# Output projection of a transformer layer: last chunk issued channel tile by channel tile, one PSUM bank for each tile

**Profiler page.** The page is one execution under the profiler, slowest core; times in us unless marked ns, Lnnn a source line. Parts: engine busy times, 40 slices in busy tenths (PEclk is TensorE's granted clock), DMA queues, the critical chain, the costliest instruction groups (busy, mean ns, idle before and its releaser), DMA issues.

```text
span 1577.1 us, 22355 instructions
## 1 busy us (share of the span) xinstructions
PE 1415.1 (90%) x9060; PEld 1010.4 (64%) x9060; DVE 689.9 (44%) x1069; ACT 401.8 (25%) x419; POOL 214.6 (14%) x92
## 2 busy tenths in 40 slices
PE   4788998669999999999999989977999998999896
PEld 1236777547888888999999979954444433434433
DVE  2647219466466445444334455656213313313315
ACT  0114225543443223332333332330101000000001
POOL 0003335335445551000000000000000000000000
PEclk7788999779999999999999999987999999999998
DMA  9984545345566336758567578522999999999993
GB/s 373 421 343 194 195 146 204 122 160 215 214 223 224 113 109 266 267 198 333 188 266 266 178 299 362 177 102 85 422 421 421 421 421 420 421 421 421 421 420 134
DMA packets 59565, 434.16 MB, mean 275 GB/s; under 512 B 6624, under 2 KB 6688, under 8 KB 7456
## 3 DMA queue, kind: packets, MB, share of 16 engines
q1 hardware_dynamic: 58176, 421.55, 67.6%
q10 hardware_dynamic: 1312, 11.50, 1.8%
HBM read 430.93 MB, written 2.10 MB: 275 GB/s over the span
## 4 chain that ended last, share of the span: by engine, by line
PE 75%; DVE 11%; DMA 8%; ACT 4%; issue 2%; ACTq 0%; SPq 0%; DVEq 0%
PE ps L381 73%; DMA ring<-w_exp 5%; DMA norm_x<-ctx_t 2%; DMA lru_m<-w_exp 2%; DVE arena L1263 1%; DVE norm_x L1145 1%; PE ps L401 1%; ACT arow L836 1%; DVE kvx L1606 1%; DVE arena L1251 0%; DVE arena L1248 0%; ACT arena L924 0%; DVE arena L1249 0%; DVE arena L1241 0%; PE ps L556 0%
## 5 line engine op out<-in xcount | busy, mean ns | idle before, releaser
L381 PE MATMUL ps<-norm_x_r,ring_r 128*128 128x256 f32 x1408 | 409.0, 290 | 13.6 <-DVE proj L1354 7.7
L381 PE MATMUL ps<-norm_x_r,arena_r 128*128 128x256 f32 (+1 forms) x1472 | 305.6, 288 | 0.0
L381 PEld LDWEIGHTS ps<-norm_x_r,ring_r 128*128 128x128 f32 x1408 | 274.2, 195 | 19.1 <-DVE proj L1354 9.7
L1395 DVE TENSOR_TENSOR ring_r<-ring,arena_r 128x2048 fp32r<-128x2048 f32 x68 | 155.8, 2292 | 221.8 <-ACT arena_r L994 191.4
L381 PEld LDWEIGHTS ps<-norm_x_r,arena_r 128*128 128x128 f32 x1472 | 241.8, 192 | 2.5
L994 ACT ACTIVATE arena_r<-ring 128x2048 fp32r<-128x2048 f32 x54 | 103.1, 1912 | 178.9 <-PE ps L381 178.9
L381 PE MATMUL ps<-ring,arena 128*64 128x512 f32 x512 | 116.0, 597 | 7.2 <-ACT arena L1073 4.6
L381 PE MATMUL ps<-arena_r,proj_r 128*128 128x256 f32 (+1 forms) x576 | 108.8, 297 | 4.8 <-DVE kvx L1606 4.8
L381 PE MATMUL ps<-ring,silu_c 128*32 128x512 f32 x768 | 93.0, 621 | 20.2 <-DMA ring<-w_ada 11.1
L381 PEld LDWEIGHTS ps<-arena_r,proj_r 128*128 128x128 f32 x576 | 86.2, 193 | 27.3 <-issue 19.5
L1097 POOL TENSOR_TENSOR ring_r<-ring,proj_r 128x1024 fp32r<-128x1024 f32 x24 | 60.3, 2533 | 217.9 <-ACT proj_r L888 153.0
(11 more groups left out here) (269 smaller groups left out, 2076.3 us busy)
## 6 DMA issues: line engine op xcount, KB each, us to landing
ring<-w_exp SPq DMA_DIRECT2D x128, 1024.0 KB, 21.2
ring<-w_ada SPq DMA_DIRECT2D x96, 1024.0 KB, 9.1
ring<-w_in SPq DMA_DIRECT2D x80, 1024.0 KB, 4.9
norm_x<-w_exp SPq DMA_DIRECT2D x32, 1024.0 KB, 19.7
ring<-w_br SPq DMA_DIRECT2D x16, 1024.0 KB, 4.8
ring<-w_out SPq DMA_DIRECT2D x16, 1024.0 KB, 6.5
con<-w_exp SPq DMA_DIRECT2D x16, 1024.0 KB, 20.3
lru_m<-w_exp SPq DMA_DIRECT2D x16, 1024.0 KB, 22.2
```

The costliest lines, as they stand in the source:

```text
L381: return pe.matmul(o, l, r, start=start, stop=stop, **kw)
L1395: dve.tensor_tensor(ring_r[:, slot], ring[:, slot], w_hi[i % 2], ALU.subtract).then_inc(split_lo, 1)
```

**Timings so far.**

| what | before |
|---|---|
| time, median of three runs | 1579.31 us |
| the profiled execution: its own time | 1578.92 us |
| the profiled execution: its span | 1577.1 us |
| PE busy | 1415.1 us (90%) |
| DVE busy | 689.9 us (44%) |
| ACT busy | 401.8 us (25%) |
| DMA mean rate over the span | 275 GB/s |
| chain that ended last | PE 75%, DVE 11%, DMA 8%, ACT 4%, issue 2% |

**Computes.**

```python
def rmsnorm(x, g):
    xf = x.astype(F32)
    y = xf * lax.rsqrt(jnp.mean(xf * xf, axis=-1, keepdims=True) + EPS)
    return (y * g.astype(F32)).astype(x.dtype)
...
    m = g[..., 0, :] * (o_att @ w_a) + g[..., 1, :] * (o_hy @ w_h) + g[..., 2, :] * (o_lru @ w_l)
    return m @ w_o
...
        x_lat = x_lat + ml[2] * merge_branches(o_att, o_hy, o_lru, gate_l, *br_p)
...
        fl = modulate(rmsnorm(x_lat, g_ffn[l]), ml[3], ml[4]).reshape(B * N, D)
        if last:
            x_lat = x_lat + ml[5] * moe_ffn(fl, *moe_p).reshape(B, N, D)
```

**Change tried.** The first three chunks of each panel keep their order but write each channel tile to a PSUM bank of its own; the panels use banks 0 to 3 and 4 to 7 in turn. In the fourth chunk (`columns_last`) the twelve products of one channel tile are issued together. TensorE raises the new semaphore `out_column` after each of the first three tiles and `ring_out` after the fourth. VectorE waits for each tile instead of for the whole panel.

```diff
+            def columns_last(bank, slot, first, hi, lo):
+
+                pe.wait_ge(split_lo, first + 1)
+                high, low = w_hi[slot % 2], ring_r[:, slot]
+                for c in range(4):
+                    o = PS[:, bank + c, 0:T]
+                    for k in range(4):
+                        kt = KT - 4 + k
+                        wh, wl = high[:, k, c * P:(c + 1) * P], low[:, k, c * P:(c + 1) * P]
+                        mm(o, wl, hi(kt), start=False, stop=False, skip_group_check=True)
+                        mm(o, wh, lo(kt), start=False, stop=False, skip_group_check=True)
+                        last = mm(o, wh, hi(kt), start=False, stop=k == 3, skip_group_check=True)
+                    last.then_inc(out_column if c < 3 else ring_out, 1)
+
-            def panel(bank, slot0, first, hi, lo, tiles=KT, ready=None, early=False, weave=None):
+            def panel(bank, slot0, first, hi, lo, tiles=KT, ready=None, early=False, weave=None, spread=False):
...
-                            o = PS[:, bank + c // 2, (c % 2) * T:(c % 2 + 1) * T]
+                            o = PS[:, bank + c, 0:T] if spread else PS[:, bank + c // 2, (c % 2) * T:(c % 2 + 1) * T]
...
-                            mm(o, wl, hi(kt), start=kt == 0 and c % 2 == 0, stop=False, skip_group_check=True)
+                            mm(o, wl, hi(kt), start=kt == 0 and (spread or c % 2 == 0), stop=False, skip_group_check=True)
...
-                    panel(2 * h, 4 * h, i * 8 + (52 + 4 * h), lambda kt: m_hi[:, kt, :], lambda kt: m_lo[:, kt, :],
-                                ready=lambda q: pe.wait_ge(operand_lo, 3 + q))
+                    hi, lo = lambda kt: m_hi[:, kt, :], lambda kt: m_lo[:, kt, :]
+                    panel(4 * h, 4 * h, i * 8 + (52 + 4 * h), hi, lo, KT - 4, ready=lambda q: pe.wait_ge(operand_lo, 3 + q), spread=True)
+                    pe.wait_ge(operand_lo, 6)
+                    columns_last(4 * h, 4 * h + 3, i * 8 + (52 + 4 * h + 3), hi, lo)
...
-                dve.wait_ge(ring_out, used(T_OUT, 4 * p + 4))
                 for c in range(4):
+                    if c < 3:
+                        dve.wait_ge(out_column, 3 * p + c + 1)
+                    else:
+                        dve.wait_ge(ring_out, used(T_OUT, 4 * p + 4))
                     kt = 4 * p + c
                     x = x_res[:, kt, :]
                     if c == 2 and p < 3:
                         split(52 + 4 * p + 5, 1, (4 * p + 5) % RING)
-                    ins = dve.scalar_tensor_tensor(out=x, in0=PS[:, 2 * (p % 2) + c // 2, (c % 2) * T:(c % 2 + 1) * T],
+                    ins = dve.scalar_tensor_tensor(out=x, in0=PS[:, 4 * (p % 2) + c, 0:T],
```

More of the change, by code:

```diff
@@ L258, in build @@
             early_split_hi early_split_lo both_high both_low latent_hi
-            split_hi split_lo operand_hi operand_lo gate_sig br_used summed merged out_used
+            split_hi split_lo operand_hi operand_lo gate_sig br_used summed merged out_column out_used
             sq2_ready norm2_mm norm2_root fl_scaled fl_ready ft_mm ft_copied tok_split
@@ L274, in build @@
          early_split_hi, early_split_lo, both_high, both_low, latent_hi,
-         split_hi, split_lo, operand_hi, operand_lo, gate_sig, br_used, summed, merged, out_used,
+         split_hi, split_lo, operand_hi, operand_lo, gate_sig, br_used, summed, merged, out_column, out_used,
          sq2_ready, norm2_mm, norm2_root, fl_scaled, fl_ready, ft_mm, ft_copied, tok_split,
```

**Forecast.** TensorE was taken to bound the output projection, with VectorE's work exposed only behind the fourth panel. The forecast was 1579.3 - 4.4 (shorter wait) - 0.2 (clock) = 1574.7 us, range 1572.4 to 1576.2 us.

**Outcome.** New time over old: 0.9969, so close to no change.

| what | before | after |
|---|---|---|
| time, median of ten runs each, same chips | 1578.86 us | 1574.27 us |
| range of the runs | 1578.40 to 1580.26 us | 1572.79 to 1575.67 us |
| span of the profiled execution | 1577.1 us | 1572.7 us |

The ratio is 0.9969 with a 95% interval of 0.9959 to 0.9979: 4.9 us faster (3.3 to 6.5 us), where the medians differ by 4.6 us.

What follows compares the result with a forecast made beforehand.

Steps and rivals of the forecast that it cites:

- VectorE's work behind the first three panels is hidden: Output projection: TensorE's 768 products run without a break for 94.35 us, so finishing tiles earlier in those panels buys nothing.
- The wait shrinks from 6.02 to 1.6 us: TensorE's pause behind the fourth panel: only the fourth tile, about 1.43 us, and a small copy remain; 4.4 us less.
- Twelve products in a row into one bank: Output projection: products stream at about 0.15 us, not 0.123, costing 5.2 us against 4.4 won; 1580 us; slower: 0.02.
- The clock may add a little: Behind the fourth panel: products summing `sqsum` may run at full clock, some 0.4 us; a second pause speaks against router gain.
- The gain should pass to the end unshrunk: After the projection: norm, router and experts wait for the sum, and expert transfers resume only as experts consume chunks.

**Why the prediction was right.**

**The cause.** The kernel became 4.9 us faster (3.3 to 6.5 us) because VectorE works on three of the last panel's four tiles while TensorE still computes. TensorE's pause behind that panel fell from 6.06 to 1.81 us. With VectorE's old wait for the whole panel put back, and the new order of products and the new banks kept, the kernel took 1578.7 us against 1578.8 us of the kernel before, and the pause was 6.04 us again. With the early start in the fourth panel alone it took 1573.6 us: all of the gain, and none of it from the first three panels.

**"VectorE's work behind the first three panels is hidden."** Right. In the kernel before, the 768 products of the four panels ran without a break for 94.35 us, and the run with the early start in the fourth panel alone was as fast as the full change.

**"The wait shrinks from 6.02 to 1.6 us."** Right in the mechanism, some 0.2 us too large in the size: 4.25 us were won where 4.4 were forecast. TensorE ends a tile every 1.44 us (12 products, 0.12 us apart at full clock; the forecast's 0.123 us and 1.47 us were an average that takes in the first products at half clock). VectorE's tiles start 1.51, 1.44 and 1.43 us apart, the first of these with a short wait for TensorE in it, so VectorE kept pace and began the last tile 0.10 us behind TensorE's end. To that add 1.50 us for the last tile, which has a small copy of its own in it and so is longer than the forecast's 1.43 us, the copy of 0.17 us behind it and 0.04 us to the sum's first product: 1.81 us. The pause follows the number of tiles left over: 6.06 us with one release, 3.23 us with two, 1.81 us with four.

**"Twelve products in a row into one bank" as the way to a slower kernel.** It did not happen: products stay 0.12 us apart, and with nothing but the order and banks changed the projection took 94.35 us, the number of before. VectorE read one bank while TensorE wrote another and neither was slowed: VectorE's operation that reads PSUM took 0.48 us then, as on the last tile, when TensorE stood still. The Trainium skill, PSUM — Partial Sum Buffer, section "Summary: rules for kernel authors", says that a read of PSUM while a matmul runs should aim at a different bank, or at least at a different quadrant of 32 partitions; as a tile here fills all 128 partitions, by that rule the bank for each tile is what makes the early read allowed. No run here left the tiles in shared banks with an early read.

**"The clock may add a little."** This is the term that was booked too small. The text named 0.4 us for the sum of squares and put 0.2 us into the total; in the profile the two products took 0.71 us in place of 1.24, as they now start 1.8 us behind the last panel, with the granted clock still at 1.00. The router was given nothing, because a second pause lies ahead of it: it did start at half level (0.50), but the clock rose about 4.0 us behind its first product in place of 5.2, and it took 9.05 us in place of 9.61. That is 1.1 us in the profile. The direction held in every profile: with the old wait and nothing filled the two stages took 1.24 and 9.61 us in both profiles, with a shorter pause 0.71 to 0.80 and 8.56 to 9.10 us in three. How much of it the time holds is open: keeping TensorE busy through the first pause, in a kernel with the old waits, shortened the stretch up to the experts by 1.9 us in two profiles, but the time by 0.6 us (-0.8 to +2.1) on one chip and by -0.2 us (-1.6 to +1.3) on another, while the stages ahead of it differ by some 1.5 us each from profile to profile. With both pauses filled the router ran at full clock in 7.08 us and the kernel was 2.7 us faster (1.3 to 4.1 us), so a gain of clock there does reach the end. The pause's 4.25 us lies inside the interval of the whole gain by itself.

**"The gain should pass to the end unshrunk."** Right. From the experts' first product to the six last products of the experts' work it is 464.2 us before and 464.5 us after; the transfers all but stand still at the router (0 to 8 GB/s in stretches of 2 us) and start again with the experts' first consumption, so they shift with it.

**What the prediction did not have.** The projection itself was 0.74 us longer in the profile after. It is no price of the change. The first products of the stage run at half clock, 0.21 us apart, until 950.2 us in the kernel before and until 951.9 us in the kernel after, eight products more, and all later ones are 0.12 us apart in both. The same order and banks took 93.65, 94.35 and 94.36 us in three other runs, and the old order 94.35, 94.38, 95.11 and 95.12 us in four. The Trainium skill, TensorE: Matmul & The Clock Gate, section "What's actually happening", reports of one kernel that the number of products which go at the low level at its start differs from run to run. The traces here fit that, with 93.65 to 95.12 us for the same 768 products over several kernels; the one kernel that was profiled twice took 95.12 and 95.11 us.

**What to carry to other kernels.**

Where one engine's work on a finished panel is exposed, finish the panel tile by tile in its last chunk and release each tile: the exposed part falls to one tile's work, provided that the consumer is idle by then and no slower than the producer (a slower one was not tried), and only at the last panel if the others are already hidden. Look at what the shortened pause does to TensorE's clock as well, and do not take a single profile for it: the level at the start of a stage moved the projection by up to 1.5 us from profile to profile.

**What the runs showed of the hardware.**

- Behind the last panel the granted clock of the kernel before averaged 0.65 in the stretch 1042 to 1044 us, so it was full for 0.6 of those 2 us (0.6 x 1.00 + 1.4 x 0.50 = 2 x 0.65) and fell to half 2.3 us behind the last product. After the change it averaged 0.56 in the stretch 1044 to 1046 us: it fell some 3.2 us behind the last panel and only 0.7 us behind the two products of the sum. Behind a pause filled with 46 products it held until 3.3 us behind those same two products (1.00 until 1050 us, 0.56 in the stretch 1050 to 1052 us, the sum ending at 1046.98 us). With the same 1.8 us pause but the early start in the fourth panel alone it averaged 0.73 in the stretch 1042 to 1044 us and so fell at about 1042.9 us, 2.3 us behind the panel and while the two products ran; with two releases and a pause of 3.2 us it averaged 0.74 in the stretch 1044 to 1046 us and so held until 4.7 us behind the panel. The distance from the last product alone does not tell when it falls.
- The router's 32 products took 9.61 us with neither pause filled, 8.64 and 8.66 us with the first one filled with products that nobody reads, and 7.08 us with the norm's 3.5 us pause filled too. The filling itself cost nothing that the chain shows: the router started 3.47 us behind the sum, as before.
